# The order of sequences and channel halves in a Hyena long convolution

### What is the reference?

```python
def bidir_long_conv(z, h_freq, skip):
    n = z.shape[1]
    zf = z.astype(jnp.float32)
    y = jnp.fft.irfft(jnp.fft.rfft(zf, n=2 * n, axis=1) * h_freq, n=2 * n, axis=1)[:, :n]
    return (y + zf * skip.astype(jnp.float32)).astype(z.dtype)

def gmlp_hyena_mixer(h, h_freq, w_in, ...):
    ...
    vb, x1, x2 = jnp.split(hb, 3, axis=-1)
    z = x1 * bidir_long_conv(vb, h_freq[:, 0], skip[0])
    z = x2 * bidir_long_conv(z, h_freq[:, 1], skip[1])
    ...

def second_block(...):
    ...
            y = gmlp_hyena_mixer(h, hyena_filter_freqs(n, *filt), *prm)        # n = 512
            yc = gmlp_hyena_mixer(hc, hyena_filter_freqs(n_ctx, *filt), *prm)  # n_ctx = 256
    ...
```

### What was edited?

One line changes: the two inner loops of the list of items change places. Before, the order within each convolution was 512 tokens half 0, 512 tokens half 1, 256 tokens half 0, 256 tokens half 1. After, it is 512 half 0, 256 half 0, 512 half 1, 256 half 1. What each item computes, and the code that all engines run over the list, stay the same.

```diff
-    items = [(n, c, o, half) for o in range(2) for n, c in ((LAT, 0), (CTX, LAT)) for half in range(2)]
+    items = [(n, c, o, half) for o in range(2) for half in range(2) for n, c in ((LAT, 0), (CTX, LAT))]
```

### What does the profiler show before the change?

One profiled execution on the slowest core, in us unless ns is written; L12 is line 12 of the kernel. 1 busy time (PEld: TensorE's weight loads), 2 busy tenths in 40 slices (PEclk: granted clock), 3 DMA queues, 4 the chain that ended last, 5 costly groups with the idle time before them and its releaser, 6 DMA issues. The chain is left out here.

```text
span 3539.5 us, 39517 instructions
## 1 busy us (share of the span) xinstructions
PE 3195.3 (90%) x15464; PEld 2498.6 (71%) x15464; DVE 1913.3 (54%) x2964; ACT 1130.4 (32%) x2065; POOL 112.9 (3%) x114
## 2 busy tenths in 40 slices
PE   6998898798889888989899897799999989989997
PEld 4876665565668663469788566688888867767875
DVE  4648698844765686642434598624234255543333
ACT  3346323254332542332122122321111134532221
POOL 0000000100100000000000021000000000000000
PEclk9999899899999998989999999899999999999998
DMA  4223311321322232221111225322222111122221
GB/s 145 85 59 126 119 48 60 131 71 36 133 100 90 66 113 111 92 86 48 48 72 48 82 72 189 144 72 91 76 72 92 51 56 25 65 76 95 95 91 52
DMA packets 57153, 299.20 MB, mean 85 GB/s; under 512 B 8375, under 2 KB 8631, under 8 KB 31080
## 3 DMA queue, kind: packets, MB, share of 16 engines
q1 hardware_dynamic: 52504, 280.87, 22.4%
q0 software_dynamic: 4496, 16.26, 1.5%
HBM read 269.05 MB, written 15.73 MB: 80 GB/s over the span
## 5 line engine op out<-in xcount | busy, mean ns | idle before, releaser
L410 PE MATMUL bank<-high,slot_high 128*128 128x512 f32 (+1 forms) x3344 | 1236.4, 370 | 122.1 <-DVE low L334 78.2
L411 PE MATMUL bank<-low,slot_high 128*128 128x512 f32 (+1 forms) x3344 | 1225.1, 366 | 0.0
L412 PE MATMUL bank<-high,slot_low 128*128 128x512 f32 (+1 forms) x3344 | 1221.4, 365 | 0.0
L390 DVE TENSOR_TENSOR slot_low<-slot,slot_high 128x2048 fp32r<-128x2048 f32 (+1 forms) x172 | 390.4, 2270 | 1050.7 <-ACT slot_high L384 1050.6
L410 PEld LDWEIGHTS bank<-high,slot_high 128*128 128x128 f32 x3344 | 633.5, 189 | 259.9 <-issue 118.4
L384 ACT ACTIVATE slot_high<-slot 128x2048 fp32r<-128x2048 f32 (+1 forms) x172 | 325.7, 1895 | 1352.0 <-PE bank L412 1159.3
L411 PEld LDWEIGHTS bank<-low,slot_high 128*128 128x128 f32 x3344 | 635.5, 190 | 109.1 <-issue 4.5
L412 PEld LDWEIGHTS bank<-high,slot_low 128*128 128x128 f32 x3344 | 633.4, 189 | 108.0
L1066 DVE TENSOR_REDUCE peak<-bank 128x1 f32<-128x128 f32 (+2 forms) x224 | 109.1, 507 | 135.9 <-PE bank L1195 48.4
L1118 ACT ACTIVATE prob<-bank,peak_bias 128x128 f32<-128x128 f32 (+2 forms) x224 | 119.8, 542 | 71.0 <-DVE peak_bias L1074 70.9
L449 PE MATMUL bank<-slot_high,low 128*128 128x256 f32 x448 | 125.7, 280 | 0.0
(11 more groups left out here) (381 smaller groups left out, 3837.2 us busy)
## 6 DMA issues: line engine op xcount, KB each, us to landing
slot<-in_gu SPq DMA_DIRECT2D x44, 1024.0 KB, 4.7
slot<-in_a_in SPq DMA_DIRECT2D x32, 1024.0 KB, 4.8
mod_raw<-in_mod SPq DMA_DIRECT2D x44, 512.0 KB, 5.0
slot<-in_e_rest SPq DMA_DIRECT2D x16, 1024.0 KB, 4.8
slot<-in_down SPq DMA_DIRECT2D x16, 1024.0 KB, 4.7
a_value<-in_mod SPq DMA_DIRECT2D x24, 512.0 KB, 3.4
spectra<-f_spectrum SPq DMA_DIRECT2D x12, 1024.0 KB, 3.8
h_spectrum<-spectra SPq DMA_DIRECT2D x12, 1024.0 KB, 4.9
```

What stands on the lines that cost most here:

```text
L390: dve.tensor_tensor(k.slot_low[s][:, 0:n], k.slot[s][:, 0:n], k.slot_high[s][:, 0:n].bitcast(F32), ALU.subtract).then_inc(k.low[s], 1)
L410: pe.matmul(out, wh, xh, start=kt == 0, stop=False)
L411: pe.matmul(out, wh, xl, start=False, stop=False)
L412: mm = pe.matmul(out, wl, xh, start=False, stop=kt == self.kt - 1)
```

### What were the times without the change?

| | before |
|---|---|
| time, median of 3 runs | 3538.1 us (3537.11 to 3541.84) |
| the profiled execution's own time | 3541.32 us |
| its span in the profile | 3539.5 us |
| mean granted TensorE clock | 0.961 |
| TensorE matmul (PE) busy | 3195.3 us, 90% |
| TensorE weight load (PEld) busy | 2498.6 us, 71% |
| VectorE (DVE) busy | 1913.3 us, 54% |
| ScalarE (ACT) busy | 1130.4 us, 32% |
| GpSimd (POOL) busy | 112.9 us, 3% |
| forward multiplications of the long convolution and the filter (L3144) | 160 of them, 74.3 us |
| multiplications of the way back (L3163) | 384 of them, 72.5 us |

### What was expected?

The prediction took VectorE to bound the stage. Waits of 22.8 us in three places plus about 1.2 for skip waits, less 8.7 of before, gave +15.3; the stage's end added 2.5. It forecast 3555 us, range 3547 to 3562.

### Faster or slower?

The edit cost 0.72% of the run time.

The changed kernel takes 3566.05 us (median of 4 runs, 3565.14 to 3566.82) against 3539.97 us for the kernel before (4 runs, 3537.11 to 3544.64): a ratio of 1.0072 with a 95% interval of 1.0055 to 1.009, slower by 26.1 us. The direction was as forecast; the time lies 4 us above the upper end of the range.

What follows compares the result with a forecast made beforehand.

Steps and rivals of the forecast that it cites:

- VectorE bounds the stage, and only waits count: In the long convolution, VectorE rarely waits once started; its work stays the same, and some 8.7 us of waits could change.
- 7.6 us for each place, from the queue on TensorE: Where a 512-token forward part stands behind a long way back, VectorE waits about 5.4 us, then 2.2 more, three times.
- 15.3 for the waits: VectorE's waits in the stage: 22.8 us for three places and about 1.2 for skip waits, less 8.7 of before.
- 2.5 for the end of the stage: At the end the last short way back stands behind a 14.08 us one, where VectorE's step takes about 11.6: +2.5 us.
- TensorE idle, which repays nothing: Between the ways back, VectorE's long steps leave TensorE idle; the prediction gave this no size in its sum.
- a term that the sum had put at about 1.2 us: VectorE's waits in the stage for results to add the skip term to, put at about 1.2 us in the new order.

### Why the direction was right and the time too low

**The cause of the loss.** In the new order a 512-token item follows another with one 256-token item between, three times. TensorE works in order, so the forward part of the second, which gives VectorE its input as pairs of PSUM banks, stands behind the long way back of the first, the multiplications that end an item (14.08 us at the full clock, 16.76 as it ran). VectorE, which has one step of the short item (11.6 us) to do meanwhile, runs out of work. Its wait for the first pair was 6.63 us, for the second 2.15, in each of the three places; with the start-up left out, the waits for first pairs went from 4.1 us in the kernel before to 19.9, and those for results of the way back, to add the skip term to, from 3.7 to 11.4. With only the transposes of the next item moved ahead of the way back, the first wait fell to 2.4 us and the kernel from 3566.05 to 3554.58 us. With an order that has no such place but ends in the same way the kernel took 3534.19 us, against 3540.63 for the kernel before, and with two such places in place of three it lost 17.1 us and not 26.1. Of the 26.1 us, 8.4 are TensorE's clock, which was at its lower level at the start of the long ways back: with constants multiplied in the idle stretches ahead of them the kernel took 3557.67 us, and the loss was 17.0 us.

**VectorE bounds the stage, and only waits count: right in the main.** Its busy time in the whole program hardly moved (1913.3 to 1910.5 us), the next stage began 24.8 us later. But the work did not stay quite the same, as the prediction had said it would: the 32 skip additions took 25.4 us before, 22.8 in the changed kernel, where VectorE waited between them, and 28.1 with the idle stretches filled.

**7.6 us for each place, from the queue on TensorE: right in kind, and nearly in size for the full clock.** The prediction took 5.4 us for the first pair and 2.2 for the second. With constants multiplied in the idle stretch, so that the clock stayed up, they were 5.8 and about 2.1 us, and the kernel was 17.0 us slower than the one before (3557.67 against 3540.63); the prediction's sum was 17.8 us (15.3 for the waits and 2.5 for the end of the stage). That the two come so close is partly luck: no wait of VectorE shows the 2.5 us there, and its skip additions were 2.7 us longer than before, which the sum put at nothing.

**"TensorE idle, which repays nothing": this step failed.** The prediction saw that TensorE would stand idle between, took that as neutral, and took the 14.08 us of the long way back over from a row in which TensorE had stood still for 0.30 us before. In the changed kernel TensorE stood idle for 7.4 to 8.4 us ahead of all four long ways back. Behind each of these the granted clock was 0.50 to 0.51, the 1.2 GHz level, over the first 5.4 us, and then 0.99 to 1.00. The first three took 16.89, 16.76 and 16.70 us and not 14.08, and the last, with the short way back behind it, 20.48. VectorE paid for it mostly in a term that the sum had put at about 1.2 us, the waits for results to add the skip term to: they measured 11.4 us. With the idle stretches filled the granted clock was 1.00 over the first 5.4 us of all four, the first three took 14.08 us again, the waits for skip results came to 0.8 us, and the kernel took 3557.67 us: 8.4 us less, which is the larger part of the 11 us by which the prediction was too low.

The Trainium skill says on its page "TensorE: Matmul & The Clock Gate", in the section "HAM oscillation — how this bites in real kernels", that matmuls which follow a wait in which TensorE was throttled start at the low clock, and that half of the time spent so is lost. The trace agrees: half of 5.4 us is 2.7 us, and the way back took 2.68 us longer.

**A row of the kernel before that told this.** Its last short way back came after an idle stretch, another short one without (start, duration, work, idle time before):

```profile
2147.52 3.75 PE L3163 MATMUL bank<-h_table,h_packed 128*128 128x128 f32 x32
2158.98 5.20 PE L3163 MATMUL bank<-h_table,h_packed 128*128 128x128 f32 x32 [7.71 <-DVE h_packed L3253]
```

The same 32 records took 5.20 us behind 7.71 us of idle time (granted clock 0.50 over the first 2.02 us) and 3.75 us without. The forecast did not use it.

Such a row tells that there is a cost, and its size only roughly. Two long ways back that followed the same 8.43 us of idle time, the first of the changed kernel and the first of the kernel with only one convolution reordered, took:

```profile
2014.18 16.89 PE L3163 MATMUL bank<-h_table,h_packed 128*128 128x256 f32 x64 [8.43 <-DVE h_packed L3253]
2014.03 15.54 PE L3164 MATMUL bank<-h_table,h_packed 128*128 128x256 f32 x64 [8.43 <-DVE h_packed L3254]
```

In the second the granted clock was 0.50 from 2014.00 to 2016.00 us, 0.74 in the next 2 us and 1.00 in the 2 us behind them. What decides how long the low clock lasts is not shown.

**What rests on less.** The remaining 2.7 us of the 11 are a matter of the starting point: the forecast took 3538.1 us for the kernel before, whose later median was 3539.97, and its 3555 us lie 0.9 below 3538.1 and the prediction's own sum. The loss of 26.1 us is 8.3 more than that sum, about what the filled stretches gave back. The 2.5 us for the end of the stage were not run apart, and no run takes away both the queue and the low clock. That the order without such places is faster than before by 6.4 us was not taken apart either; VectorE's waits beside its first fell there from 10.8 to 3.7 us, and its stage begins with a shorter forward part.

### What carries over to other kernels?

When items go through an engine in a fixed order of stages, look at what stands on it between the end of one item's work and the start of what the next engine needs: a short item between two long ones gives the waiting engine too little to do while a long way back and a long start run one behind the other. When a change makes TensorE wait several microseconds ahead of work on the path, price that work from a row with a like idle time before it, not from one in a busy stretch, and allow for a range: here 14.08 us became 15.54 to 16.89. And count the places: three cost 26.1 us, two 17.1.

### What did the runs show of the hardware?

- After 7.4 us without a matmul (granted clock 0.68 on average over them) TensorE ran at 0.50 for 5.4 us. In the run with the transposes moved ahead, 5.90 us of idle time were followed by a way back of 16.38 us, and in two kernels the same 8.43 us by one of 16.89 and one of 15.54; with 0.60 us of idle time it took 14.08 us at a clock of 1.00.
- Eight multiplications whose results nobody reads, put in front of each of the four long ways back, in a bank that was about to be overwritten, made the kernel 8.4 us faster, by keeping the clock up. They did not slow VectorE beside them: its products of 128x1024 took 1.22 us there, and 1.21 at the same place without them.
